# Norm diagonals on ScalarE, a shared split of the first x, and an earlier normalisation of the second group in the kv stage of a hybrid decoder layer

## The edit

1. The diagonals `dg` of groups 1 to 3 are made by ScalarE with two to four small copies scaled by a column, and no longer by VectorE. The one of group 4 stays on VectorE.
2. In step `xs(0)` the high parts of x are made by both engines, two columns blocks of each half by ScalarE and two by VectorE. The squares move from VectorE to ScalarE, and the addition that folded four blocks of squares into two is dropped, so TensorE sums four blocks in `dm(0)` where it summed two.
3. Half of the low part of weight feature 1 moves from GpSimd to VectorE.
4. The order of steps changes ahead of `kv(0, 5)`: `xn(1)` comes before that unit and not after it, `dm(1)` and `conv(0, 0)` come before `ws(7)`, and the DMA of the last feature's weights is issued on its own behind that of the second group's rows.

```diff
@@ schedule
-    s += [("ws", 6), ("ws", 7), ("dm", 1)] + kv(0, 5) + [("xn", 1), ("conv", 0, 0)] + kv(0, 6) + [("ba", 1), ("xs", 1), ("st", 4)]
+    s += [("ws", 6), ("dm", 1), ("conv", 0, 0), ("ws", 7), ("xn", 1)] + kv(0, 5) + kv(0, 6) + [("ba", 1), ("xs", 1), ("st", 4)]
@@ sync
-        kv_weights(6, 8, "kv6")
-        sp.wait_ge(sem["xh_ok"], 1)
+        kv_weights(6, 7, "kv6")
+        sp.wait_ge(sem["xl_ok"], 2)
+        sp.wait_ge(sem["wh0_ok"], 1)
         sp.dma_start(hp(1), io["xw1"]).then_inc(sem["x_in0"], 16)
+        kv_weights(7, 8, "kv0a")
@@ tensor, dm(0)
-                    for k in (4, 5):
-                        mm = pe.matmul(psum[:, 6, 0:W0], ones0, sq0[:, k], start=False, stop=(k == 5))
+                    for k in range(4, KT):
+                        mm = pe.matmul(psum[:, 6, 0:W0], ones0, sq0[:, k], start=False, stop=(k == KT - 1))
@@ scalar, xs(0) and dg
-                        for k in range(4 * i, 4 * i + 4):
-                            fn(ACT.Copy, x_hi[0][:, k], x_raw[:, k], "xh_ok" if k % 4 == 3 else None, scale=vec[:, V_PRE + k:V_PRE + k + 1])
+                        for k in (4 * i, 4 * i + 1):
+                            fn(ACT.Copy, x_hi[0][:, k], x_raw[:, k], "xh_ok" if k % 4 == 1 else None, scale=vec[:, V_PRE + k:V_PRE + k + 1])
                         wait(("kv0a", "kv0b")[i], 16)
                         fn(ACT.Copy, w_split[0][i][0], w_split[0][i][2], "wh0_ok")
+                        fn(ACT.Square, sq0[:, 4 * i:4 * i + 4], x_raw[:, 4 * i:4 * i + 4], "sq_ok")
+            elif kind == "dg" and arg[0] < 4:
+                j = arg[0]
+                c0 = 2 * j
+                wait("k_in", 16)
+                wait("rr_ok", root_turn[j])
+                wait("n_mm", turn[j] - 1)
+                fn(ACT.Copy, dg[:, 0:HALO], ident[:, P - HALO:], scale=rcol[:, c0 - 1:c0])
+                for c in range(2):
+                    fn(ACT.Copy, dg[:, HALO + P * c:HALO + P * c + P], ident, "dg_ok" if c and j < 3 else None, scale=rcol[:, c0 + c:c0 + c + 1])
+                if j == 3:
+                    fn(ACT.Copy, dg[:, W0:W3], ident[:, 0:DS], "dg_ok", scale=rcol[:, 8:9])
@@ vector, xs(0), ws(1) and dg
-                    op = TT(sq0[:, ks], x_raw[:, ks], x_raw[:, ks], ALU.mult)
-                    own(op) if i else to(op, "sq_ok")
-                    wait("xh_ok", i + 1)
-                    for k in range(4 * i, 4 * i + 4):
+                    for k in (4 * i + 2, 4 * i + 3):
+                        op = TS(x_hi[0][:, k], x_raw[:, k], vec[:, V_PRE + k:V_PRE + k + 1], None, ALU.mult)
+                    to(op, "xl_ok")
+                    wait("xl_ok", 3 * i + 1)
+                    for k in (4 * i + 2, 4 * i + 3, 4 * i, 4 * i + 1):
+                        if k == 4 * i:
+                            wait("xh_ok", i + 1)
...
-                to(TT(sq0[:, 4:6], sq0[:, 4:6], sq0[:, 6:8], ALU.add), "sq_ok")
-            elif kind == "dg":
+            elif step == ("ws", 1):
+                wait("wh_ok", 1)
+                (hi, lo, whole), = w_split[1]
+                to(TT(lo[:, D // 2:], whole[:, D // 2:], hi[:, D // 2:].bitcast(F32), ALU.subtract), "xl_ok")
+            elif step == ("dg", 4):
...
-                if off:
-                    before_ = max(c0 - 1, 0)
-                    TS(dg[:, 0:HALO], ident[:, P - HALO:], rcol[:, before_:before_ + 1], None, ALU.mult)
-                if j == 3:
-                    TS(dg[:, W0:W3], ident[:, 0:DS], rcol[:, 8:9], None, ALU.mult)
-                to(TT(dg[:, off:off + 2 * P].rearrange("p (c i) -> p c i", c=2), rep(ident, P, 2, P), bc(rcol[:, c0:c0 + 2], P, 2, P), ALU.mult),
-                   "dg_ok")
@@ gpsimd, ws
-                    for c in range(0, hi.shape[-1], D // 2):
+                    for c in range(0, D // 2 if f == 1 else hi.shape[-1], D // 2):
```

More of the change, by code:

```diff
@@ L548, in first_unit @@
                 pe.wait_ge(sem["xh_ok"], i + 1)
+                pe.wait_ge(sem["xl_ok"], 3 * i + 1)
                 pe.wait_ge(sem["wh0_ok"], i + 1)
@@ L551, in first_unit @@
                     pe.matmul(out, w_hi[0][k], x_hi[0][:, k], start=(k == 0), stop=False)
-                pe.wait_ge(sem["xl_ok"], 2 * i + 1)
+                pe.wait_ge(sem["xl_ok"], 3 * i + 2)
                 for k in ks:
                     pe.matmul(out, w_hi[0][k], x_lo[0][:, k], start=False, stop=False)
-                pe.wait_ge(sem["xl_ok"], 2 * i + 2)
+                pe.wait_ge(sem["xl_ok"], 3 * i + 3)
                 for k in ks:
@@ L607, in _ @@
                         pe.wait_ge(sem["wl2_ok"], f)
+                        if f == 1:
+                            pe.wait_ge(sem["xl_ok"], 7)
                     if x_low and f == 0:
-                        if j > 0:
-                            pe.wait_ge(sem["xl_ok"], j + 4)
+                        pe.wait_ge(sem["xl_ok"], j + 7)
                     for k in range(KT):
@@ L1053, in _ @@
                     wait(("", "kv1", "kv2", "", "kv4", "", "kv6")[f], 16)
+                if f == 7:
+                    wait("kv0a", 32)
                 for i, (hi, _, whole) in enumerate(w_split[f]):
@@ L1350, in _ @@
                 for i, half_in in enumerate(("x_in0", "x_in0b")):
-                    ks = slice(4 * i, 4 * i + 4)
                     wait(half_in, 16)
-                    op = TT(sq0[:, ks], x_raw[:, ks], x_raw[:, ks], ALU.mult)
-                    own(op) if i else to(op, "sq_ok")
-                    wait("xh_ok", i + 1)
-                    for k in range(4 * i, 4 * i + 4):
+                    for k in (4 * i + 2, 4 * i + 3):
[5 more added lines that the diff above has]
+                            wait("xh_ok", i + 1)
                         op = STT(out=x_lo[0][:, k], in0=x_raw[:, k], scalar=vec[:, V_PRE + k:V_PRE + k + 1], in1=x_hi[0][:, k].bitcast(F32),
@@ L1362, in _ @@
                     to(TT(lo, whole, hi.bitcast(F32), ALU.subtract), "xl_ok")
-                to(TT(sq0[:, 4:6], sq0[:, 4:6], sq0[:, 6:8], ALU.add), "sq_ok")
-            elif kind == "dg":
-                j = arg[0]
-                c0 = 9 if j == 4 else 2 * j
-                wait("k_in", 16)
[L1369 to L1372, removed]
-                if off:
-                    before_ = max(c0 - 1, 0)
-                    TS(dg[:, 0:HALO], ident[:, P - HALO:], rcol[:, before_:before_ + 1], None, ALU.mult)
-                if j == 3:
-                    TS(dg[:, W0:W3], ident[:, 0:DS], rcol[:, 8:9], None, ALU.mult)
-                to(TT(dg[:, off:off + 2 * P].rearrange("p (c i) -> p c i", c=2), rep(ident, P, 2, P), bc(rcol[:, c0:c0 + 2], P, 2, P), ALU.mult),
-                   "dg_ok")
+            elif step == ("ws", 1):
[3 more added lines that the diff above has]
+            elif step == ("dg", 4):
+                wait("k_in", 16)
+                wait("rr_ok", root_turn[4])
+                wait("n_mm", turn[4] - 1)
+                to(TT(dg[:, 0:2 * P].rearrange("p (c i) -> p c i", c=2), rep(ident, P, 2, P), bc(rcol[:, 9:11], P, 2, P), ALU.mult), "dg_ok")
             elif kind == "xn":
```

## The computation

```python
h = _rms_norm(x, p['ln_mix_pre'])            # x * rsqrt(mean(x*x) + eps) * gain
... = jnp.split(h @ p['w_in'], ...)          # kv stage: the 1024 columns of k and v
conv = sum(xx[:, i:i + L] * conv_w[i] for i in range(CONV_W))
qkv = jax.nn.silu(conv)
```

## The kernel as it stood

| what | before |
|---|---|
| median of 3 runs | 513.96 us |
| the profiled execution | 514.0 us |
| its span on the slowest core | 511.6 us |
| spans of the eight cores | 505.2 to 511.6 us |
| busy: TensorE / VectorE / ScalarE / GpSimd | 93% / 49% / 32% / 23% |
| mean granted TensorE clock, slowest core | 0.977 |

### One profiled run, no edit

How to read it: one execution, slowest core, us unless ns; L and a number is a source line. 1 busy time by engine, 2 the same in 40 slices (tenths; PEclk the granted TensorE clock), 3 DMA queues, 4 the chain that set the end, 5 groups by cost and what they waited for, 6 DMA issues and landing times.

```text
span 511.6 us, 9928 instructions; the slowest of 8 cores (505.2 to 511.6 us)
## 1 busy us (share of the span) xinstructions
PE 477.6 (93%) x4091; PEld 443.3 (87%) x4091; DVE 248.7 (49%) x551; ACT 162.4 (32%) x335; POOL 116.4 (23%) x163
## 2 busy tenths in 40 slices
PE   3967999999999997999899999999989999999995
PEld 3966999999999984568788999889989999999994
DVE  4776797878734996556132456523116111111002
ACT  5634565343575213436452211211022000000101
POOL 0863040655663940230000000003330000000001
PEclk9987999999999998899999999999999999999998
DMA  8981510004275762245555212238996888888881
GB/s 237 332 302 46 181 51 0 3 15 151 82 248 207 250 203 82 80 168 165 149 193 179 83 46 79 85 103 266 333 303 195 292 290 289 297 286 275 297 275 42
DMA packets 26476, 91.60 MB, mean 179 GB/s; under 512 B 3480, under 2 KB 4524, under 8 KB 25536
## 3 DMA queue, kind: packets, MB, share of 16 engines
q1 hardware_dynamic: 26432, 90.98, 54.2%
HBM read 88.61 MB, written 2.42 MB: 178 GB/s over the span
## 4 chain that ended last, share of the span: by engine, by line
PE 77%; DVE 14%; ACT 5%; issue 2%; DMA 1%; SPq 0%; DVEq 0%; ACTq 0%
PE psum L503 40%; PE psum L613 14%; PE psum L508 7%; PE psum L667 3%; DVE tmp L1481 2%; DVE tmp L1482 2%; ACT big L1006 2%; DVE z L1419 2%; DVE hpre L1390 1%; DMA kvw<-in_kvw 1%; ACT z L1006 1%; PE psum L886 1%; DVE dg L1375 1%; PE psum L894 1%; PE psum L540 1%
## 5 line engine op out<-in xcount | busy, mean ns | idle before, releaser
L503 PE MATMUL psum<-hlast,ring 128*128 128x132 f32 (+2 forms) x672 | 86.8, 287 | 0.0
L503 PEld LDWEIGHTS psum<-hlast,ring 128*128 128x128 f32 x672 | 82.0, 193 | 2.6 <-issue 0.9
L503 PE MATMUL psum<-vb,ring 128*128 128x132 f32 x672 | 75.9, 276 | 0.0
L503 PEld LDWEIGHTS psum<-vb,ring 128*128 128x128 f32 x672 | 75.8, 190 | 0.0
L1419 DVE SCALAR_TENSOR_TENSOR z<-psum,vec,z 128x256 f32<-128x256 f32 x96 | 46.5, 484 | 3.4
L1004 ACT ACT_TABLE_LOAD x25 | 32.1, 1283 | 27.4 <-DVE lnk L1427 8.2
L503 PE MATMUL psum<-at,ring 128*128 128x132 f32 x352 | 39.9, 276 | 0.0
L503 PEld LDWEIGHTS psum<-at,ring 128*128 128x128 f32 x352 | 39.8, 190 | 0.1
L613 PE MATMUL psum<-x_lo,w_hi 128*128 128x260 f32 (+1 forms) x272 | 37.8, 283 | 0.0
L1761 DVE TENSOR_TENSOR big<-psum,rb 128x264 f32<-128x264 f32 x22 | 9.4, 433 | 58.2 <-PE psum L503 56.9
L613 PEld LDWEIGHTS psum<-x_lo,w_hi 128*128 128x128 f32 x272 | 35.3, 189 | 0.4
(11 more groups left out here) (384 smaller groups left out, 800.5 us busy)
## 6 DMA issues: line engine op xcount, KB each, us to landing
ring<-in_wp SPq DMA_DIRECT2D x130, 512.0 KB, 4.7
at<-in_xt SPq DMA_DIRECT2D x7, 512.0 KB, 10.6
kvw<-in_kvw SPq DMA_DIRECT2D x3, 1024.0 KB, 14.2
ring<-in_wp SPq DMA_DIRECT2D x8, 384.0 KB, 5.2
hpre<-in_xw SPq DMA_DIRECT2D x2, 1040.0 KB, 15.2
hlast<-in_xw SPq DMA_DIRECT2D x1, 1056.0 KB, 7.3
hpre<-in_xw SPq DMA_DIRECT2D x2, 520.0 KB, 6.2
at<-in_memt SPq DMA_DIRECT2D x2, 512.0 KB, 4.4
```

Source lines behind the costliest of these rows:

```text
L503: mm = pe.matmul(out, ring[:, a % RING, P * b:P * b + P], rhs(k0 + i), start=(k0 + i == 0), stop=(k0 + i == last - 1))
```

## A guess before measuring

The prediction took TensorE to bound the kv stage. A gain of 10.6 us, against 0.9 us for more matmuls of squares, partly taken back, was put at about 9.5 us: 504.4 us, range 501.5 to 508.5.

## On the chip

The kernel now needs 1.1% less time.

The changed kernel takes 508.53 us (median of 4 executions, 508.16 to 508.99), and the kernel before takes 513.96 us (median of three, 512.73 to 515.13). Some executions take longer by several per cent, whatever the kernel, with a lower granted clock on one half of the cores or on both (a fourth one of the kernel before took 584.68 us), and all times and ratios here leave these out. The ratio of the two kernels is 0.989, with a 95% interval of 0.9857 to 0.9923. So the changed kernel is faster, by about 5.6 us by the ratio (4.0 to 7.3), and the forecast was 504.4 us (501.5 to 508.5).

What follows compares the result with a forecast made beforehand.

Steps and rivals of the forecast that it cites:

- what bounds the stage: kv stage: TensorE bounds it, always busy from 52 to 83 us, but for 14.9 of 22 us from 30 to 52.
- the length of the new stretch: Unit (0, 4) end to unit (1, 0) start: matmuls, three units, gate rows, transposes and about 1 us waiting make 11.6 us.
- two waits: TensorE, 30 to 52 us: waits 4.3 us for the diagonal and 3.0 us for normalised rows; slow units follow each.
- The rival that was named: Hold-up and low clock move to VectorE's x copies or later weight split and rows: 516 us; within 0.5% 0.05, slower 0.02.
- GpSimd holds VectorE up: Diagonal before the spreading matmul: VectorE's four-column operation takes 4.63 us, held up until GpSimd's last low-part operation ends at 33.6.
- the gain of the stretch: From the end of unit (0, 4) to unit (1, 0): 22.2 us becomes 11.6, a gain of 10.6 us.
- the term: At the start: two more matmuls of squares cost 0.9 us at the slower clock.
- a part came back: After the start: a later wait of TensorE for weights takes back some of the 0.9 us for squares; no size given.
- All behind it follows the stage's end: After the kv stage: TensorE is saturated from 52 to 124 us, so everything later also comes about 9.5 us sooner.

Runs made afterwards that it cites:

- order and diagonals, old start: The changed kernel with ScalarE making all high parts of the first x, VectorE folding squares to two blocks, GpSimd the whole low part of feature 1: 508.85 us, ratio 0.9904.

## Afterwards

### Why the change gained 5.6 us and the prediction said 9.5

**The cause of the gain.** The kernel before starved TensorE twice in the first group of the kv stage, and on most cores its clock fell behind the waits. The larger cause was the normalised rows of group 1, which stood behind a convolution on VectorE: TensorE waited 3.0 us for them on every core. Making them one unit sooner, with nothing but the order of steps and DMAs changed, gave 509.69 us, a ratio of 0.9912, most of what the whole change gives (508.53 us, 0.989). The smaller one was the diagonal on VectorE, held up by GpSimd: ScalarE making it gave, alone, a ratio of 0.9948, and holding GpSimd back for it 0.9972. With both, the stretch of TensorE's work from the first transposes of the gate rows of group 0 to those of group 1 takes 14.4 us on every core, where it took 16.8 to 25.2.

**Why 5.6 us and not 9.5.** The forecast was summed up from the losses of the one core whose profile had been read, the slowest. The gains follow the mean of the eight cores, as each kernel that was tried shows:

| against the kernel before | stretch, mean of 8 cores | less by | gain by the ratio | its 95% interval |
|---|---|---|---|---|
| diagonals on ScalarE alone | 17.8 us | 2.3 us | 2.7 us | 1.2 to 4.2 |
| GpSimd held back alone | 18.3 us | 1.8 us | 1.4 us | 0.4 to 2.5 |
| new order alone | 15.5 us | 4.6 us | 4.5 us | 2.7 to 6.4 |
| order and diagonals, old start | 14.4 us | 5.7 us | 4.9 us | 3.1 to 6.8 |
| the whole change | 14.4 us | 5.7 us | 5.6 us | 4.0 to 7.3 |

Each mean is from one profiled execution; before it is 20.1 us. On core 5 alone the stretch became shorter by 7.1, 6.7, 9.9, 10.8 and 10.8 us in the five rows, in each case more than the interval of the gain allows.

**Right: what bounds the stage, and the length of the new stretch.** It was said that TensorE sets the time, that two waits and the slow matmuls behind them go, and that on the profiled core the 22.2 us from the end of unit (0, 4) to the start of unit (1, 0) would become 11.6. From the spreading matmul to unit (1, 0) that core, core 5, now takes 11.7 us (32.14 to 43.87). The rival that was named, that the hold-up and the low clock would only move to other work, did not come: the clock between 24 and 54 us is 1.00 on all cores, and VectorE's eight operations on the rows took 3.25 us.

**Right: GpSimd holds VectorE up.** It was read from one coincidence in time, a four-column operation of 4.63 us that ends with GpSimd's last. With GpSimd kept still, the same operation took 0.22 us on all eight cores. The Trainium skill, on the page "SBUF — State Buffer" under "Who interferes with whom", says that a VectorE operation with two inputs in SBUF, or one in a two-port mode, contends with GpSimd, and that one of the two blocks wholly for the other's instruction. By that rule a wait is at most one GpSimd operation, about 1.3 us here; the traces agree on four cores (0.95 to 0.98 us where 0.22 is the length undisturbed, then 1.56 where it is 0.42) but not on core 5, where one wait lasted over several. Why it did so there is open.

**Wrong: the gain of the stretch, put at 10.6 us.** This step took the stretch on the profiled core, 22.2 us to become 11.6, for what the program would gain. Between the two transposes core 5 had taken 25.2 us, the eight cores 20.1 in the mean, and three of them 16.8 to 18.5. The mean gain of the stretch is 20.1 - 14.4 = 5.7 us, and the mean of the eight spans fell by 4.9 (508.1 to 503.3). The time of the program is that of the slowest core, and which one that is changes from one execution to the next: in 18 further executions of the kernel before, core 5 was the slowest once. The mean span of the eight cores was 508.6 us in these, and it is 503.3 in the four of the changed kernel, 5.3 less; the slowest core lay 3.6 us above the mean and lies 2.7 above it now. So when one core's accidental loss goes, the next slowest sets the time. The page of the slowest core is by its choice the one that shows an accidental loss at its largest.

**The start: the term was right, core 5's start was not all in it.** The sum had 0.9 us for two more matmuls of squares. They cost that: 1.92 us after 1.04, on every core. The row of 1.04 us had been taken for one at the slower clock, but the clock was 1.00 there. As was forecast, a part came back, and in the mean of the cores the way from the first matmul to the first transposes grew by 0.3 us. On core 5 the whole start was later by 2.5 us: its first matmul came 1.1 us later (9.60 after 8.52) and the way took 19.2 us after 17.8. That is mostly chance, since with the old start that way also took from 17.2 to 19.3 us, and the first matmul came at 9.5 to 9.6 us in the mean of the cores in the four other kernels that were tried, at 9.1 before and 9.4 after. The forecast's own terms, 10.6 less 0.9, give 9.7 us and more with what comes back, not 9.5.

**"All behind it follows the stage's end": so in the mean, not on core 5.** In the mean of the eight cores the lead is 5.2 us at about 240 us and 4.9 at the end. Core 5, whose sum the forecast was, led by 8.1 us at 241 us and by 5.1 at the end. The other 3 us went in two places around 241 and 251 us, where 16 matmuls took 3.48 us after 2.07 and 8 took 3.40 after 1.89, at a granted clock of 0.57 and 0.52 after 1.00, with the wait ahead of the first unchanged at 1.9 us. In the other three executions this core took 504.3 to 504.6 us and not 506.5, so the change did not cause it. The Trainium skill says, on the page "TensorE: Matmul & The Clock Gate", "What's actually happening", that where the clock changes varies from run to run of one kernel. The trace agrees as far as one execution each of two kernels can: the same wait was followed by full clock in one and by about half of it in the other.

**The range.** The measured 508.53 us lies just outside its upper end of 508.5, which had been drawn around one core's sum and left no room for the choice of the slowest of eight.

### What to carry to other kernels

Before a wait seen on the slowest core is priced, look at the same instruction on every core: here an operation that took 0.2 us on one core and 4.6 on another was worth about its mean loss, not its largest. Small VectorE operations on the critical path did badly beside a long unbroken row of GpSimd operations; another engine, or a gap in GpSimd's work, took the hold-up away. And when an engine in order feeds TensorE, the work that TensorE needs next goes ahead of the work that only has to be done some time; here that one move gave most of the gain.

### What the runs showed that was not expected

- A VectorE operation can be held up over several GpSimd operations that follow each other: 4.63 us on core 5, while GpSimd's took about 1.3 us each. On four other cores the same operation got in when the one under way had ended. Why core 5 differed is open.
- Whether it happens hangs on when GpSimd pauses. On cores 1 and 4 it had a gap at that moment, of 0.57 and 1.34 us, because it waited for ScalarE's high part of a weight, and ScalarE had waited 2.0 and 2.8 us for that weight's DMA; there the operation took 0.22 us. On core 3 GpSimd had no such gap, and the operation took 0.49 us: it got in when the GpSimd operation under way ended.
- On core 5 a wait of the same length (1.94 us in the kernel before, 1.95 in the changed one) was followed by matmuls at full clock in the one and at about half in the other. What one core loses so late, about 3 us, is as large as a part of the change.
